# mLSTM heads: one gate group goes ahead of the samples' inter-chunk products, the next two move up by a place, and none stays between the state products and the turned head rows

## The chip, the cores and the metric

The kernel runs on one core of a Trainium2 chip. The metric is device time in microseconds (us). A core has five engines that run their own instruction streams and meet through semaphores: TensorE (PE in the profile; PEld is its weight load), VectorE (DVE), ScalarE (ACT), GpSimd (POOL) and SyncE (SP). SyncE and GpSimd issue the DMA transfers here. TensorE's clock has two levels, 1.2 and 2.4 GHz; the profile gives the granted clock as a share of the upper one.

## The reference, cut to what matters

One layer of a decoder is run for a prompt of 256 tokens and for 8 samples of 4 tokens each (288 tokens in all). One combined input projection feeds an mLSTM mixer of 4 heads x 128 and a sparse attention; both are gated, merged and projected, and a mixture of 32 experts follows. The change lies in the mLSTM heads. For one chunk of one head:

```python
s = jnp.einsum('bhtd,bhsd->bhts', q_, k_) * w
num = jnp.einsum('bhts,bhsd->bhtd', s, v_) + w_inter[..., None] * jnp.einsum('bhvk,bhtk->bhtv', C, q_)
den = jnp.sum(s, axis=-1) + w_inter * jnp.einsum('bhk,bhtk->bht', n, q_)
h = num / jnp.maximum(jnp.abs(den), jnp.exp(-m_row))[..., None]
...
C_new = wc[..., None, None] * C + jnp.einsum('bhs,bhsv,bhsk->bhvk', ws, v_, k_)
n_new = wc[..., None] * n + jnp.einsum('bhs,bhsk->bhk', ws, k_)
```

The samples start from a state C that is read from memory (the inter-chunk product `C q` is theirs alone here); the prompt starts from zero. The sigmoid gates on the merged branches (`ga`, `gb`) and on the mLSTM output (`mo`) are further columns of the same input projection.

## The kernel before, in words

The program is one instruction stream per engine, in an order written out by hand. The layer goes through stages that are divided by barriers: the input projection with the four mLSTM heads as its last part, four rounds of attention, the output projections with the router, and the experts.

The columns of the gates (`GATE_CHUNKS`, chunks 2 to 6 of the projection, each of four groups) are not computed in one go. A gate group (`gate_groups(1)`, by way of `col_group`) is 8 matmuls of 128 x 128 weights on 288 tokens, and depends on nothing but its weights; groups are put between the steps of the heads, where TensorE would otherwise wait. `HEAD_GATES` says how many stand at each of five places of a head (one each; in head 3 none at the last). ScalarE takes each group out with a sigmoid, in the same order as TensorE fills them. One group is done ahead of the heads.

A head `h` runs on TensorE in this order: turn k to rows (`krow`), spread the decay row (`M`), scores (`S`), a gate group, turn the samples' old state (`CT`, two halves, which ScalarE copies to `CTh`), intra-chunk products (`num`), the samples' inter-chunk products with the old state (`numI`, which wait for ScalarE's copies), a group, their sum over the samples' blocks (`numIT`), a group, the products for the new state (`Cp`, `Cs` twice, `ns`; they wait for VectorE's `state_ops`), a group, the turned head rows (`hmT`), a group.

TensorE fills PSUM banks in two rings of four, `v` (emptied by VectorE) and `s` (emptied by ScalarE). `fill` waits until the bank's last content, four fills ago, is drained.

VectorE follows: normalise the intra-chunk rows, copy `numI` out (`inter_rows`), combine with `numIT` (`head_rows`), scale v and the weights for the state (`state_ops`), copy `Cp`, update the eight samples' states from `Cs` and `ns` (`new_state`), and multiply `hmT` by its gate.

SyncE loads the weight chunks of the projection (`load`: it waits for the last group of the chunk that lay in the same slot) and in the same queue stores each head's new state (`store_state`, two transfers after `new_state`). After head 3 it also issues the stores of `n_prompt` and `n_sample`. GpSimd loads the old state of heads 2 and 3 once a stored one has left its buffer, and the first round's cache and window rows once the last two gate chunks are filled.

After head 3 comes the barrier: each engine drains, adds to `stage_left`, and waits until all five have done so (GpSimd adds its share early):

```python
def barrier(eng, who):

    n = barriers[who] = barriers.get(who, 0) + 1
    eng.drain().then_inc(sem("stage_left"), 1)
    eng.wait_ge(sem("stage_left"), 5 * n)
```

Of the kernel before, what the change touches and what calls it, by code (L numbers as in the profile page):

```python
# [55 lines left out]
HEAD_GATES = [(1, 1, 1, 1, 1), (1, 1, 1, 1, 1), (1, 1, 1, 1, 1), (1, 1, 1, 1, 0)]  # L56
# [89 lines left out]

def program(nc, a, outs):
    _, CC = constants()
    ncols = max(e for _, e in CC.values())
    (y_prompt, y_sample, kv_prompt, kv_sample, win_prompt, win_sample,  # L150
     C_prompt, n_prompt, m_prompt, C_sample, n_sample, m_sample) = outs
    ctx = ExitStack()
    with ctx:
# [5 lines left out]
        def sem(name):  # L159
            if name not in names:  # L160
                names[name] = ctx.enter_context(nc.semaphore(name))
            return names[name]
# [12 lines left out]
        def K(name, rows=P, lo=0, hi=None):  # L175
            b, e = CC[name]
            return C[0:rows, b + lo:(b + hi if hi is not None else e)]
# [42 lines left out]
        def fill(pe, ring, tag):  # L220
            n = len(tags[ring])
            tags[ring].append(tag)
            if n >= 4:
                pe.wait_ge(sem(f"{ring}_drained"), n - 3)
            return (bank_v if ring == "v" else bank_s)[n % 4]

        def filled(ring, ins):
            ins.then_inc(sem(f"{ring}_filled"), 1)
# [8 lines left out]
        def after(eng, ring, tag):  # L237

            n = len(tags[ring]) - 1 - tags[ring][::-1].index(tag)
            eng.wait_ge(sem(f"{ring}_drained"), n + 1)  # L240
# [187 lines left out]
        def ze(i, n, c, w):  # L428
            return zr[0:n, i, c:c + w]
# [884 lines left out]
        def _(pe):  # L1314
            def mm(out, l, r, first, last):
                return pe.matmul(out, l, r, start=first, stop=last)  # L1316

            def tr(out, in_):
                n = in_.shape[0]
                return pe.transpose(out, in_, ident[0:n, 0:n])  # L1320
# [85 lines left out]
            def col_group(c, m):  # L1406
                col_open(c, m)
                for t in range(8):
                    col_step(c, m, t)
# [7 lines left out]
            def gate_groups(count):  # L1417
                for _ in range(count):
                    col_group(*next(groups))
# [99 lines left out]
            for h in range(MH):  # L1519
                q_, k_ = mq[:, h, :], mq[:, 4 + h, :]  # L1520
                b = fill(pe, "v", ("krow", h))
                for i, (o, n) in enumerate(TILES):
                    last = tr(b[0:n, o:o + P], k_[:, o:o + n])
                filled("v", last)
                b = fill(pe, "v", ("M", h))
                filled("v", mm(b[:, 0:NTOK], K("head_row", 4, h * P, (h + 1) * P), gM[0:4, :], True, True))
                b = fill(pe, "v", ("S", h))
                mm(b[:, 0:256], k_[:, 0:128], q_[:, 0:256], True, True)
                mm(b[:, 256:384], k_[:, 128:256], q_[:, 128:256], True, True)
                filled("v", mm(b[0:32, 384:416], k_[:, 256:288], q_[:, 256:288], True, True))  # L1530
                gate_groups(HEAD_GATES[h][0])
                pe.wait_ge(sem(f"state_C_{h % 2}"), 16 * (h // 2 + 1))
                for half in range(2):
                    b = fill(pe, "s", ("CT", h, half))
                    for j in range(4):
                        bb = half * 4 + j
                        last = tr(b[:, j * P:(j + 1) * P], C0h[:, h % 2, bb * P:(bb + 1) * P])
                    filled("s", last)
                after(pe, "v", ("S", h))
                b = fill(pe, "v", ("num", h))  # L1540
                S_ = STt[:, h % 2, :]
                one = K("one")
                v_ = [ze(i, n, ZV + h * MD, MD) for i, (o, n) in enumerate(TILES)]
                mm(b[:, 0:128], S_[:, 0:128], v_[0], True, True)
                mm(b[:, 128:129], S_[:, 0:128], one, True, True)
                mm(b[:, 129:257], S_[:, 128:256], v_[0], True, False)
                mm(b[:, 129:257], S_[:, 256:384], v_[1], False, True)
                mm(b[:, 257:258], S_[:, 128:256], one, True, False)
                mm(b[:, 257:258], S_[:, 256:384], one, False, True)
                mm(b[0:32, 258:386], S_[0:32, 384:416], v_[2], True, True)  # L1550
                filled("v", mm(b[0:32, 386:387], S_[0:32, 384:416], one[0:32, :], True, True))
                after(pe, "s", ("CT", h, 1))
                b = fill(pe, "v", ("numI", h))
                for j in range(2):
                    for c in range(4):
                        bb = 4 * j + c
                        mm(b[32 * c:32 * c + 32, j * P:(j + 1) * P], q_[:, 256:288], CTh[:, h % 2, bb * P:(bb + 1) * P], True, True)
                filled("v", mm(b[0:32, 256:264], q_[:, 256:288], n0T[:, h:32:4], True, True))
                gate_groups(HEAD_GATES[h][1])
                pe.wait_ge(sem("inter_rows"), h + 1)  # L1560
                b = fill(pe, "v", ("numIT", h))
                mm(b[0:32, 0:128], K("own_batch", P, 0, 32), numI[:, h % 2, 0:128], True, False)
                filled("v", mm(b[0:32, 0:128], K("own_batch", P, 32, 64), numI[:, h % 2, 128:256], False, True))

                gate_groups(HEAD_GATES[h][2])
                pe.wait_ge(sem("state_ops"), h + 1)
                kr = krow[:, h % 2, :]
                b = fill(pe, "v", ("Cp", h))
                mm(b[:, 0:128], vw[:, h % 2, 0:128], kr[:, 0:128], True, False)
                mm(b[:, 0:128], vw[:, h % 2, 128:256], kr[:, 128:256], False, True)  # L1570
                mm(b[0:1, 128:256], WT[:, h % 2, 255:256], kr[:, 0:128], True, False)
                filled("v", mm(b[0:1, 128:256], WT[:, h % 2, 383:384], kr[:, 128:256], False, True))
                for half in range(2):
                    b = fill(pe, "v", ("Cs", h, half))
                    for j in range(4):
                        bb = half * 4 + j
                        last = mm(b[:, j * P:(j + 1) * P], vwb[0:32, h % 2, bb * P:(bb + 1) * P], kr[0:32, 256:384], True, True)
                    filled("v", last)
                b = fill(pe, "v", ("ns", h))
                filled("v", mm(b[0:8, 0:128], wsb[0:32, h % 2, :], kr[0:32, 256:384], True, True))  # L1580

                gate_groups(HEAD_GATES[h][3])
                pe.wait_ge(sem("head_rows"), h + 1)
                b = fill(pe, "v", ("hmT", h))
                for i, (o, n) in enumerate(TILES):
                    last = tr(b[:, o:o + n], hrw[0:n, h % 2, o:o + P])
                filled("v", last)
                gate_groups(HEAD_GATES[h][4])
# [227 lines left out]
        def _(ve):  # L1816
# [51 lines left out]
            def row_chunk(c):  # L1868
                _, w_, zc = ROW_CHUNKS[c]
                for i, (o, n) in enumerate(TILES):  # L1870
                    b = got(("row", c, i))
                    if i < 2:
                        tt(zr[0:n, i, zc:zc + w_], b[0:n, 0:w_], rowbias[0:n, zc:zc + w_], add, VD)
                        continue
                    parts = quarters(w_)
                    for j, (c0, cw) in enumerate(parts):
                        tt(zr[0:n, i, zc + c0:zc + c0 + cw], b[32 * j:32 * j + n, 0:cw], rowbias[0:n, zc + c0:zc + c0 + cw], add,
                           VD if j == len(parts) - 1 else None)
# [830 lines left out]
```

## Time and profile before

| | us |
|---|---|
| median of 3 runs | 1452.84 |
| lowest and highest | 1452.40, 1453.09 |
| the profiled execution: its time | 1451.59 |
| the profiled execution: its span | 1449.5 |

The profile is one execution, taken by the hardware profiler; its times count from the start of the span. Busy time of a matmul is modelled at its end, so single matmuls overlap in a timeline; the chain of waits gives the pieces without overlap. Idle time of an engine is put down to what released it. A fp32 matmul shows as two records or more (a gate group of 8 matmuls is "x16").

### The profile page before, as it was taken

Reading aid. Unit: us, or ns where it says so; the run is one execution under the profiler, and the core shown is the slowest. Engines: PE = TensorE matmul, PEld = TensorE weight load, DVE = VectorE, ACT = ScalarE, POOL = GpSimd, SP = SyncE. Lnnn points to the kernel's source line nnn. Section 1 sums busy time; section 2 is a strip of 40 time slices with the busy share of each in tenths; the row PEclk is TensorE's granted clock in tenths of the full one; section 3 lists DMA queues with packets and bytes.
Section 4 is the critical chain, followed back from the end, with each engine's and each line's share of the span. In section 5 each row is a group of like instructions: output and inputs, shape, how many; then the busy total and the mean of one; then the engine's idle time right before and its main releaser. Section 6 shows DMA issues by size and latency. Waiting matters only on the chain.

```text
span 1449.5 us, 21927 instructions
## 1 busy us (share of the span) xinstructions
PE 1372.4 (95%) x8470; PEld 655.7 (45%) x8470; DVE 631.1 (44%) x1574; ACT 324.2 (22%) x599; POOL 83.8 (6%) x127
## 2 busy tenths in 40 slices
PE   4999999999999999999999999999999999999997
PEld 2467677777776533333333333333333333333333
DVE  1275444478774764443333233422343233323343
ACT  3013322266640241111111111111111111111110
POOL 2201000222202200000000000000000000000000
PEclk9899999999999999999999999999999999999999
DMA  9877843444617879999999999999999999999996
GB/s 337 297 263 248 329 137 111 165 147 147 219 45 260 333 294 427 427 428 427 428 428 428 428 428 427 428 428 428 428 428 428 428 427 428 428 428 428 428 428 256
DMA packets 65224, 502.01 MB, mean 346 GB/s; under 512 B 6372, under 2 KB 12440, under 8 KB 40331
## 3 DMA queue, kind: packets, MB, share of 16 engines
q1 hardware_dynamic: 54708, 463.07, 77.3%
q0 software_dynamic: 10464, 38.23, 7.7%
q8 instruction: 34, 0.56, 0.2%
q14 instruction: 18, 0.15, 0.0%
HBM read 495.71 MB, written 9.15 MB: 348 GB/s over the span
## 4 chain that ended last, share of the span: by engine, by line
PE 51%; DMA 40%; DVE 3%; ACT 2%; issue 2%; SPq 0%; POOL 0%; DVEq 0%; ACTq 0%; POOLq 0%
DMA arena<-in_w_gu 39%; PE bank_v L1316 34%; PE bank_s L1316 15%; PE bank_s L1320 2%; DVE arena L1823 1%; ACT arena L2321 1%; DMA arena<-in_w_ada 1%; DVE arena L1835 1%; DMA x_rows<-in_x_sample 1%; ACT arena L1204 0%; ACT x_rows L2321 0%; PE bank_v L1320 0%; ACT L2321 0%; DVE arena L1827 0%; DVE arena L1838 0%
## 5 line engine op out<-in xcount | busy, mean ns | idle before, releaser
L1316 PE MATMUL bank_v<-arena 128*64 128x512 f32 (+16 forms) x4908 | 815.6, 467 | 40.6 <-DMA arena<-in_w_gu 27.4
L1316 PEld LDWEIGHTS bank_v<-arena 128*64 128x64 f32 (+8 forms) x4908 | 335.2, 136 | 504.7 <-issue 369.0
L1316 PE MATMUL bank_s<-arena 128*64 128x512 f32 (+4 forms) x2024 | 421.8, 497 | 7.4 <-ACT arena L1204 6.4
L1316 PEld LDWEIGHTS bank_s<-arena 128*64 128x64 f32 (+3 forms) x2024 | 180.0, 142 | 191.8 <-issue 136.0
L1087 DVE TENSOR_SCALAR arena<-bank_v 128x512 f32<-128x512 f32 x32 | 22.1, 692 | 401.5 <-PE bank_v L1316 401.5
L1076 DVE TENSOR_TENSOR arena<-bank_v,arena 128x512 f32<-128x512 f32 x128 | 82.5, 686 | 122.7 <-PE bank_v L1316 122.7
L1201 ACT ACTIVATE arena<-arena 128x512 f32<-128x512 f32 x31 | 19.5, 630 | 374.2 <-DVE arena L1087 374.2
L1320 PEld LDWEIGHTS bank_s<-const_tables,arena 128*128 128x128 f32 (+3 forms) x601 | 70.7, 169 | 49.0 <-issue 33.3
L1320 PE MATMUL bank_s<-const_tables,arena 128*128 128x128 f32 (+3 forms) x601 | 91.9, 284 | 0.7 <-DVE arena L1823 0.4
L1081 DVE TENSOR_TENSOR x_rows<-x_rows,arena 128x512 f32<-128x512 f32 x128 | 82.8, 688 | 2.2
L1823 DVE TENSOR_TENSOR arena<-bank_v,arena 32x128 f32<-32x128 f32 (+10 forms) x125 | 47.2, 377 | 60.1 <-PE bank_v L1316 35.7
L1820 DVE COPY arena<-bank_v 128x256 f32<-128x256 f32 (+15 forms) x118 | 36.5, 309 | 71.4 <-PE bank_v L1316 53.1
L2321 ACT ACTIVATE arena<-bank_s 128x512 f32<-128x512 f32 (+7 forms) x119 | 52.1, 438 | 38.7 <-PE bank_s L1320 32.0
L1823 DVE TENSOR_TENSOR arena<-arena 128x1 f32<-128x1 f32 (+20 forms) x156 | 53.7, 344 | 11.2 <-ACT arena L2321 6.0
L1259 POOL TENSOR_TENSOR arena<-arena,x_rows 128x256 f32<-128x256 f32 x2 | 1.4, 722 | 934.5 <-ACT arena L2321 934.5
L1207 ACT ACTIVATE arena<-bank_s 128x288 f32<-128x288 f32 x31 | 12.8, 411 | 188.1 <-PE bank_s L1320 188.1
L2321 ACT ACT_TABLE_LOAD x27 | 34.6, 1283 | 37.5 <-DVE arena L1823 17.8
L1209 ACT ACTIVATE arena<-bank_s 128x512 f32<-128x512 f32 x31 | 18.5, 597 | 98.7 <-PE bank_s L1316 98.7
L1201 ACT ACT_TABLE_LOAD x31 | 39.8, 1283 | 0.7 <-ACT arena L2321 0.2
L2553 POOL DMA_INDIRECT arena<-in_cache_nsa_kv,arena x32 | 30.6, 956 | 94.6 <-PE bank_v L1316 53.7
L1175 ACT ACTIVATE arena<-bank_s 128x512 f32<-128x512 f32 x32 | 19.1, 597 | 66.4 <-PE bank_s L1316 66.4
L2321 ACT ACTIVATE arena<-bank_s,arena 128x288 f32<-128x288 f32 x28 | 14.0, 501 | 86.0 <-PE bank_s L1316 85.8
(131 smaller groups left out, 664.5 us busy)
## 6 DMA issues: line engine op xcount, KB each, us to landing
arena<-in_w_gu SPq DMA_DIRECT2D x128, 2048.0 KB, 24.1
arena<-in_w_dn SPq DMA_DIRECT2D x64, 2048.0 KB, 21.6
arena<-in_w_ada SPq DMA_DIRECT2D x12, 2048.0 KB, 11.7
arena<-in_w_in SPq DMA_DIRECT2D x10, 2048.0 KB, 10.2
arena<-in_state_win_kv POOLq DMA_DIRECT2D x8, 512.0 KB, 7.3
arena<-in_w_out SPq DMA_DIRECT2D x2, 2048.0 KB, 19.2
out_win_sample<-in_state_win_kv POOLq DMA_DIRECT2D x1, 4064.0 KB, 27.0
x_rows<-in_x_prompt POOLq DMA_DIRECT2D x4, 512.0 KB, 8.4
```

What stands on the lines that cost most here:

```text
L1076: ins = ve.tensor_tensor(cb[0:n, half, :], ebank(2 + half)[0:n, :], gate2[0:n, i // 2, half * 512:half * 512 + 512], mul)
L1081: ins = ve.tensor_tensor(x[0:n, i, hs], x[0:n, i, hs], cb[0:n, half, :], add)
L1087: ve.tensor_scalar(gbuf, ebank(0)[:, :], 7.0, None, mn).then_inc(sem("g_ready"), 1)
L1175: se.activation(xr[:, :], ebank(5)[:, :], ACT.Copy).then_inc(sem("rows_copied"), 1)
L1201: se.activation(sgb, gbuf, ACT.Sigmoid, scale=1.702).then_inc(sem("sigmoid_ready"), 1)
L1209: se.activation(yb[:, :], ebank(4)[:, :], ACT.Copy).then_inc(sem("y_drained"), 1)
L1316: return pe.matmul(out, l, r, start=first, stop=last)
L1320: return pe.transpose(out, in_, ident[0:n, 0:n])
L1820: v(ve.tensor_copy(out, in_), name)
L1823: v(ve.tensor_tensor(out, p, q, op), name)
L2321: s(se.activation(out, in_, f, **kw), name)
L2553: pool.indirect_dma_start(out=pts[r % 2][:, m, :], out_offset=None, in_=rows, in_offset=bass.IndirectOffsetOnAxis(idx_u[:, 8 * r + m:8 * r ...
```

## The change

In each head the group of the second place goes ahead of the wait for `CT` and of `numI`; the third place is now between `numI` and `numIT`, the fourth between `numIT` and the state products, and the place between the state products and the turned head rows is gone. The number of groups, their order, ScalarE's stream and all other streams are unchanged.

```diff
                 filled("v", mm(b[0:32, 386:387], S_[0:32, 384:416], one[0:32, :], True, True))
+                gate_groups(HEAD_GATES[h][1])
                 after(pe, "s", ("CT", h, 1))
                 b = fill(pe, "v", ("numI", h))
...
                 filled("v", mm(b[0:32, 256:264], q_[:, 256:288], n0T[:, h:32:4], True, True))
-                gate_groups(HEAD_GATES[h][1])
+                gate_groups(HEAD_GATES[h][2])
                 pe.wait_ge(sem("inter_rows"), h + 1)
                 b = fill(pe, "v", ("numIT", h))
...
-                gate_groups(HEAD_GATES[h][2])
+                gate_groups(HEAD_GATES[h][3])
                 pe.wait_ge(sem("state_ops"), h + 1)
...
                 filled("v", mm(b[0:8, 0:128], wsb[0:32, h % 2, :], kr[0:32, 256:384], True, True))

-                gate_groups(HEAD_GATES[h][3])
                 pe.wait_ge(sem("head_rows"), h + 1)
                 b = fill(pe, "v", ("hmT", h))
```

## Rows read from the trace of the kernel before

**Rows 1.** The page: TensorE's busy time, share and instructions; its clock in 40 slices.
```profile
PE 1372.4 (95%) x8470; PEld 655.7 (45%) x8470; DVE 631.1 (44%) x1574; ACT 324.2 (22%) x599; POOL 83.8 (6%) x127
...
PEclk9899999999999999999999999999999999999999
```

**Rows 2.** Waits of TensorE, 160 to 290 us: total, times, longest.
```profile
PE bank_v L1316 <- ACT x_rows L2321: 2.9, 4, 0.7
```

**Rows 3.** Timeline of TensorE, heads 1 and 3: start, us, instructions, [idle before].
```profile
205.12 0.64 PE L1316 MATMUL bank_v<-x_rows,arena 128*32 128x128 f32 x16 [0.71 <-ACT x_rows L2321]
...
258.88 4.15 PE L1316 MATMUL bank_s<-arena 128*128 128x288 f32 x16
```

**Rows 4.** Chain of waits, head 1, in order of time: start, us, what.
```profile
205.12 0.67 PE bank_v L1316 x16
...
210.41 4.08 PE bank_s L1316 x16
214.49 3.33 PE bank_v L1316 x26
```

**Rows 5.** Chain of waits from the last gate group to the first round.
```profile
278.92 4.08 PE bank_s L1316 x16
283.00 0.41 PE bank_v L1320 x3
...
284.02 0.03 DVEq L247
...
284.10 1.97 PE bank_s L1316 x32
286.06 3.41 PE bank_v L1316 x52
```

**Rows 6.** Timeline of VectorE, head 1 (state operations) and head 3 (updates).
```profile
213.03 1.21 DVE L1823 TENSOR_TENSOR arena<-arena 32x1024 f32<-32x1024 f32 x1
...
277.85 3.40 DVE L1832 SCALAR_TENSOR_TENSOR arena<-arena,bank_v 128x128 f32<-128x128 f32 x9 [0.52 <-PE bank_v L1316]
```

**Rows 7.** Timeline of SyncE's queue: loads of the fourth and last gate chunk.
```profile
162.23 0.37 SPq L2632 DMA_DIRECT2D arena<-in_w_in  x1
...
221.10 0.58 SPq L2632 DMA_DIRECT2D arena<-in_w_in  x1
```

**Rows 8.** DMA issues, these two loads: count, KB each, us to landing.
```profile
arena<-in_w_in SPq DMA_DIRECT2D x1, 2048.0 KB, 30.6
...
arena<-in_w_in SPq DMA_DIRECT2D x1, 2048.0 KB, 11.3
```

**Rows 9.** Timeline of SyncE's queue: first and last of head 3's four stores.
```profile
281.34 0.36 SPq L2643 DMA_DIRECT2D out_C_prompt<-arena  x1
...
282.70 0.51 SPq L2643 DMA_DIRECT2D out_n_sample<-arena  x1
```

**Rows 10.** The barrier's line, SyncE's drain: duration in ns, start in us.
```profile
L247 SPq DRAIN  x1: 205/205/205, 283.3 to 283.3; - x1
```

**Rows 11.** Timeline of TensorE, the first 60 us and the last matmuls.
```profile
15.00 4.67 PE L1320 MATMUL bank_s<-const_tables,x_rows 128*128 128x128 f32 x24 [7.42 <-DVE x_rows L1827]
...
26.48 1.93 PE L1316 MATMUL bank_v<-arena 128*32 128x256 f32 x32
31.96 3.64 PE L1316 MATMUL bank_v<-arena 128*32 128x256 f32 x32 [3.55 <-DMA arena<-in_w_ada]
...
39.36 20.83 PE L1316 MATMUL bank_v<-arena 128*128 128x512 f32 x101 [2.42 <-DVE arena L1823]
...
1441.58 0.64 PE L1316 MATMUL bank_v<-arena 64*32 64x256 f32 x8
```

**Rows 12.** Windows: stretch, its length, busy us, granted clock, DMA share, GB/s.
```profile
31.00:31.10 0.10, 0.00 (x0) 0.00 (x0) 0.00 (x0) 0.00 (x0) 0.00 (x0) 0.53 0.99 369
44.60:44.80 0.20, 0.20 (x2) 0.18 (x1) 0.00 (x0) 0.00 (x0) 0.20 (x1) 0.85 1.09 365
1444.10:1444.20 0.10, 0.00 (x0) 0.00 (x0) 0.00 (x0) 0.00 (x0) 0.00 (x0) 0.61 1.19 492
```

## The prediction

> **What bounds the kernel now.** I read the page first. TensorE is busy for 95% of the span, and its granted clock is 0.9 or more in all slices but one early one [rows 1]; so the question is which microseconds TensorE loses around the four heads, and to whom. Its waits from 160 to 290 us answer that: four waits for ScalarE's copy of the turned state, 2.9 us in all, and nothing else that repeats [rows 2]. The timeline of head 1 shows where: behind the intra-chunk products TensorE sits idle for 0.71 us and starts `numI` at 205.12, when the second of ScalarE's two copies is there [rows 3]. The chain of waits prices the pieces of a head: `numI` 0.67, a gate group 4.08, the state products 3.33 us, and `numIT` 0.54 (from 205.12 + 0.67 + 4.08 = 209.87 to 210.41) [rows 4]. TensorE sets the pace, and the edit can win four idle gaps and no more. At the end of head 3 the picture is another: after the last group and the turned rows comes a barrier that all five engines must reach before TensorE goes on at 284.10 [rows 5].
>
> **What the change removes.** The group ahead of `numI` ends 4.08 us after the intra-chunk products. ScalarE copies the state before it turns to that group, and was 0.71 us late; so the copies are done 3.4 us before TensorE asks. All four gaps go: 4 x 0.71 = 2.84 us.
>
> **What it moves at no cost.** Between `numI` and `numIT`, and between `numIT` and the state products, there is still one group each, so what these cover is covered as before. The tighter of the two: VectorE needs from the end of `numIT` (210.41) to the end of its last preparing operation (213.03 + 1.21 = 214.24) 3.83 us [rows 4, 6], against a group of 4.08. The 0.25 us of slack stays.
> The banks: a bank is refilled four fills later, so the turned rows need that of `Cp`, whose copies come ahead of VectorE's 3.40 us of state updates, thus before 277.85, while the state products run to 278.92 [rows 5, 6]. The updates themselves end at 281.25, 2.33 us after the products. In heads 0 to 2 the group in the last place (4.08) covers that.
> SyncE's and GpSimd's queues: the weights of the fourth gate chunk were asked for by 162.6 us [rows 7] and took 30.6 [rows 8], so they are there at 193.2. Their first group, the second movable one of head 1, moves ahead by two gaps and `numIT` (1.96 us) from 210.41 to about 208.4; it doesn't wait. The state stores, and behind them the load of the last gate chunk on SyncE and the next state on GpSimd, move back by at most 3.4 us (4.08 less the gaps won so far). That load was issued at 221.10 [rows 7] and took 11.3 us [rows 8]; its first group opens head 3, at 258.88 [rows 3] less three gaps, 256.8: over 20 us of cover.
>
> **Where it costs: the end of head 3.** Before, the fourth group and the turned rows stood between the state products and the barrier. Now the group stands ahead, and nothing covers the tail. The new end is put together from the old times. One group more ahead of head 3's products, four gaps less: all that hangs on them moves by 4.08 - 2.84 = +1.24 us. VectorE's last update, 281.25 before, ends at 282.49. Then two engines still have to reach the barrier.
> VectorE has one product left; from the fill of the turned rows (283.00 + 0.41) to its drain at 284.05 it took 0.64 us [rows 5]. So it is there at 283.1.
> SyncE may issue the stores of head 3 only now: four in a row, from 281.34 to 282.70 + 0.51 = 283.21 [rows 9], and its drain, 0.21 us, at 283.3 [rows 10]. It is there 2.26 us after VectorE's last update. Before, that was 283.51, and the barrier opened only at 284.05, when VectorE had drained [rows 5]; SyncE's issues cost nothing. Now they are last: 282.49 + 2.26 + 0.05 = 284.80, against 284.10. Head stage: **+0.70 us**, the four gaps included.
>
> **What a longer wait does to TensorE.** The turned rows end at 278.92 + 1.24 + 0.41 = 280.57, so TensorE is idle for 4.2 us up to 284.80, where it was 0.70. Two idle stretches of the trace tell what may follow. In one, TensorE stopped at 28.41 and waited 3.55 us for weights [rows 11]; its granted clock fell to 0.50, the 1.2 GHz level, at 31.0, 2.6 us into the idle time [rows 12]. In the other, behind the last matmul at 1442.22 [rows 11], it fell 1.9 us later, at 1444.1 [rows 12]. (An idle stretch of 7.42 us ahead of 15.00 carries no fall in the records; but the 24 turns behind it took 0.19 us each [rows 11], where three turns in the head stage take 0.41 [rows 5], so I don't read it as a clock that held.) 4.2 us is longer than both waits, so I expect the clock to fall before the rounds begin.
> The price is read twice. The same 32 matmuls took 1.93 us at 2.4 GHz and 3.64 us behind the first fall: 1.71 us lost. And dense work from 39.36 on [rows 11] ran low until about 44.66, inside the slice that shows 0.85 [rows 12]: 5.30 us at (3.64 - 1.93) / 3.64 = 0.47 lost, 2.49 us. On the chain after the barrier TensorE's own pieces follow one another without a wait [rows 5], so such a loss is paid in full. I take the middle, **2.1 us**; below it lies nothing (the clock holds), above it 2.49.
> The Trainium skill ("TensorE: Matmul & The Clock Gate", section "HAM oscillation — how this bites in real kernels") warns of idle gaps between bursts, after which the next burst starts at the lower clock; by that rule too the sum is 1455.6, and 1453.5 if it did not hold here. The trace agrees: the clock fell within the 3.55 us gap.
>
> **Does the rest pass it on?** The expert weights stream to the end, but by the code the loads of expert 1 wait until TensorE has filled expert 0's products, so the stream is tied to TensorE and shifts with it. The window rows of the first round, asked for when the last gate group is filled, start earlier; TensorE waits for none of them in the trace, so nothing is won.
>
> **Sum.** +1.24 - 0.54 (284.05 less 283.51, the slack that SyncE had) = +0.70; with the clock +2.1: **+2.8 us**. On the profiled execution (span 1449.5, time 1451.59) that gives a span of 1452.3 and a time of 1454.4; the median of the runs shown is 1.25 us above that execution, so 1452.84 + 2.8 = **1455.6 us**. About 0.2%, 2.9 us here, is what a measurement of this kernel can tell from no change; the forecast lies just inside it.
>
> **The rivals.**
> Clock holds, tail shows: +0.70, 1453.5 us. For it: the trace has no fall at a wait for other engines, only at one for weights and at the end. Against it: 1.9 and 2.6 us of idle time were enough.
> The other side, SyncE is not last: with quicker issues VectorE's 283.1 would open the barrier, -0.9, 1451.9 us; with no tail at all -2.84, 1450.0. It decides once SyncE needs under 1.56 us after VectorE's last update (284.05 - 282.49) instead of 2.26. Against it: the four issues alone take 1.87 us [rows 9].
> A new wait in each head, the state products starting late: if VectorE came 0.5 us later to its operations behind `numIT`, it would outrun the slack of 0.25 by 0.25 in each of four heads, +1.0 on top of 2.8, 1456.6 us. Against it: what it does between `numI` and `numIT` lies below a whole group.
> The change not doing what it says, the gap staying ahead of `numI`, would need ScalarE to reach the copies after the group; in its stream they come first. I leave that no chance of its own.
>
> **How the numbers follow.** Tail and clock 0.75, clock holds 0.14, other side 0.06, new wait 0.05. The first case has its own range of 1454.8 to 1456.5: a loss from 1.3 to 2.9 us, some 0.4 beyond either row, since a fall may come at another point of the wait. It straddles the border at 1455.75; 0.42 of its 0.75 lie below. Within 0.2%: 0.42 + 0.14 + 0.04 of the other side = 0.60; slower: 0.33 + 0.05 = 0.38; faster: 0.02, the rest of the other side. The range from 1453.1 to 1456.7 takes in the clock that holds and leaves out the other side.
>
> **What would show it.** Right: no wait of TensorE ahead of `numI`; the state products without a new wait; SyncE's drain the last at the barrier, some 0.7 us later than 284.05; TensorE idle for about 4.2 us there; a granted clock under 1.00 in the slices after it, and the first matmuls of the rounds near twice as long. Wrong: VectorE last at the barrier, a granted clock of 1.00 from 280 to 295 us, or a gap that is still there ahead of `numI`.

## The result, and the profile of the changed kernel

The changed kernel takes 1456.46 us (median of 7 runs, 1454.25 to 1461.61), beside 1452.84 us (7 runs, 1451.82 to 1454.07) for the kernel before: a ratio of 1.0029, 95% interval 1.0017 to 1.0040. It is slower: the medians lie 3.6 us apart (0.25%), the ratio says 0.29%. Two later comparisons of the same pair gave 1.0037 (1.0025 to 1.0048) and 1.0044 (1.0031 to 1.0057), with medians 5.3 and 6.1 us apart. The profiled execution took 1455.70 us, with a span of 1453.5 us.

The page, first TensorE's row and then its clock in 40 slices, looks like the old one [rows 1]:

```profile
PE 1370.4 (94%) x8470; PEld 655.6 (45%) x8470; DVE 631.0 (43%) x1574; ACT 324.2 (22%) x599; POOL 83.8 (6%) x127
...
PEclk9999999999999999999999999999999999999999
```

The same 8470 instructions are as busy as before; a slice of 36 us is too wide for what happened. TensorE's waits from 160 to 295 us (total, times, longest) answer to [rows 2]:

```profile
PE bank_s L1316 <- SPq L247: 4.0, 1, 4.0
PE bank_v L1316 <- DMA arena<-in_w_ada: 2.3, 1, 2.3
```

The four waits for ScalarE's copies, 2.9 us, are gone. In their place stands one wait of 4.0 us, released by SyncE at the barrier's line. (The wait for `in_w_ada` lies ahead of the heads and varies from execution to execution; the change doesn't touch it.) TensorE's timeline shows the start of `numI` in head 0 and the end of head 3, against [rows 3, 5]:

```profile
174.06 4.15 PE L1316 MATMUL bank_s<-arena 128*128 128x288 f32 x16
178.13 0.64 PE L1316 MATMUL bank_v<-x_rows,arena 128*32 128x128 f32 x16
...
277.09 3.49 PE L1316 MATMUL bank_v<-arena 128*128 128x128 f32 x26
280.51 0.61 PE L1320 MATMUL bank_v<-const_tables,arena 128*128 128x128 f32 x3
285.16 3.50 PE L1316 MATMUL bank_s<-const_tables,arena 128*64 128x128 f32 x32 [4.04 <-SPq L247]
288.49 1.91 PE L1316 MATMUL bank_v<-const_tables,arena 128*64 128x128 f32 x32
```

`numI` follows its group without a gap. State products and turned rows follow each other, then TensorE waits 4.04 us, and the first 32 matmuls of the rounds take 3.50 us; the chain of before has them at 1.97 [rows 5]. Who was last is in the rows of the barrier's line (duration of each drain in ns, its start):

```profile
L247 DVEq DRAIN  x1: 17/17/17, 283.7 to 283.7; - x1
L247 SPq DRAIN  x1: 206/206/206, 284.9 to 284.9; - x1
```

VectorE is there 1.2 us before SyncE. The chain of waits (start, us, what) says why, against [rows 5, 9, 10]:

```profile
282.57 0.34 DVE arena L1832
...
282.99 0.37 SPq L2643
...
283.41 0.43 SPq L2643
...
283.88 0.44 SPq L2643
...
284.35 0.49 SPq L2643
...
284.91 0.21 SPq L247
285.11 0.04 issue
285.16 3.50 PE bank_s L1316 x32
288.66 3.41 PE bank_v L1316 x52
```

From VectorE's last update it goes through four DMA issues and a drain of SyncE's, none of which lay on it before. The windows (stretch, length, busy us of PE, PEld, DVE, ACT and POOL, granted clock, DMA share, GB/s) show the clock:

```profile
275.00:280.00 5.00, 5.00 (x34) 3.98 (x32) 2.92 (x8) 0.50 (x1) 1.62 (x2) 1.00 0.18 32
280.00:285.00 5.00, 1.12 (x8) 0.50 (x6) 3.12 (x9) 0.00 (x0) 0.00 (x0) 0.65 0.64 226
285.00:290.00 5.00, 4.84 (x60) 4.84 (x62) 0.99 (x6) 1.53 (x4) 0.00 (x0) 0.67 0.28 76
290.00:295.00 5.00, 5.00 (x79) 4.54 (x76) 4.09 (x11) 2.27 (x5) 0.37 (x1) 1.00 0.00 0
281.40:281.60 0.20, 0.00 (x0) 0.00 (x0) 0.17 (x1) 0.00 (x0) 0.00 (x0) 0.78 1.18 451
```

It is low within the wait, and still low in the first part of the rounds. The last line dates the fall: 0.78 in a stretch that goes from 1.00 to 0.50 puts it at about 281.5, only 0.4 us after the last turned row ended (280.51 + 0.61 = 281.12). That comes back below.

Where the 4.0 us between the two profiled spans lie can be read off starts in TensorE's timelines:

| stretch | before | after | difference |
|---|---|---|---|
| start to the decay row of head 0 (165.52; 165.80) | 165.52 | 165.80 | +0.28 |
| heads and barrier (to 284.10; 285.16) | 118.58 | 119.36 | +0.78 |
| first matmuls of the rounds (to 292.66; 295.26) | 8.56 | 10.10 | +1.54 |
| all that follows | 1156.84 | 1158.24 | +1.40 |

The second and third are the change: +2.3 us. The last lies behind work that the change doesn't touch; most of it is VectorE's wait for `mod_rows` at the output projections, here

```profile
DVE arena L1820 <- DMA arena<-mod_rows: 7.9, 1, 7.9
```

and 6.7 us before. In the other two profiles of the changed kernel, e9 and e11 below, that wait is 7.0 us; what follows the first rounds is as long there (1158.74 and 1158.32), but with a fall of the clock between 506 and 515 us that this profile doesn't have. So the +1.40 is not counted as the change's. But +2.3 us is less than the 3.6 to 6.1 us between medians: one profile doesn't hold the whole loss. This is what the experiments had to find.

### The profile page after: what moved, and what is told of

Read it like the earlier page. It is cut to its first block, busy times and chain, and to the rows that moved or that the text cites. A ratio compares the mean times of both kernels' runs of the same rounds, so it can differ in the third digit from the quotient of the medians.

```text
span 1453.5 us, 21927 instructions
## 1 busy us (share of the span) xinstructions
PE 1370.4 (94%) x8470; PEld 655.6 (45%) x8470; DVE 631.0 (43%) x1574; ACT 324.2 (22%) x599; POOL 83.8 (6%) x127
## 4 chain that ended last, share of the span: by engine, by line
PE 47%; DMA 44%; DVE 4%; ACT 2%; issue 2%; POOL 0%; SPq 0%; DVEq 0%; ACTq 0%; POOLq 0%
DMA arena<-in_w_gu 40%; PE bank_v L1316 30%; PE bank_s L1316 14%; PE bank_s L1320 2%; DVE arena L1823 2%; DMA arena<-mod_rows 1%; ACT arena L2321 1%; DMA arena<-in_w_in 1%; DVE arena L1835 1%; DMA x_rows<-in_x_sample 1%; DMA arena<-in_w_ada 1%; DVE arena L1832 0%; ACT arena L1204 0%; DVE x_rows L1823 0%; POOL arena L2547 0%
## 5 line engine op out<-in xcount | busy, mean ns | idle before, releaser
L1207 ACT ACTIVATE arena<-bank_s 128x288 f32<-128x288 f32 x31 | 12.8, 412 | 188.1 <-PE bank_s L1320 188.1
L2321 ACT ACTIVATE arena<-arena 128x256 f32<-128x256 f32 (+18 forms) x55 | 28.7, 521 | 19.7 <-DVE arena L1823 14.8
```

The costliest lines, as they stand in the source:

```text
L2321: s(se.activation(out, in_, f, **kw), name)
```

## The experiments

The first theory is the prediction's: what is lost is lost at the end of head 3, by the tail and the clock behind the wait, and heads 0 to 2 only win their gaps. Its rival, which came up with the result: in heads 0 to 2 the state products and the turned rows, now back to back, let the clock fall as well. Each run stands against the kernel before on the same chip:

| run | median us (runs) | before, median us | difference | ratio, 95% interval |
|---|---|---|---|---|
| e1_warm | 1458.64 (12) | 1453.66 | +5.0 | 1.0028 (1.0019 to 1.0036) |
| e2_sp_early | 1455.80 (12) | 1453.66 | +2.1 | 1.0009 (0.9999 to 1.0018) |
| e3_heads_0_to_2 | 1453.28 (12) | 1453.66 | -0.4 | 0.9999 (0.9987 to 1.0010) |
| e4_split | 1450.79 (12) | 1453.66 | -2.9 | 0.9981 (0.9972 to 0.9990) |
| e5_head_3 | 1457.86 (9) | 1452.79 | +5.1 | 1.0035 (1.0022 to 1.0048) |
| e7_rows_behind_group | 1450.84 (12) | 1452.79 | -2.0 | 0.9984 (0.9976 to 0.9993) |
| e8_back_to_back | 1453.84 (12) | 1452.79 | +1.1 | 1.0003 (0.9993 to 1.0014) |
| e9_after_again | 1458.09 (10) | 1452.79 | +5.3 | 1.0037 (1.0025 to 1.0048) |
| e10_group_between | 1455.72 (11) | 1452.77 | +3.0 | 1.0024 (1.0014 to 1.0034) |
| e11_after_third | 1458.83 (5) | 1452.77 | +6.1 | 1.0044 (1.0031 to 1.0057) |
| e12_back_to_back_again | 1453.70 (12) | 1452.77 | +0.9 | 1.0004 (0.9994 to 1.0015) |
| e13_between_warm | 1452.87 (12) | 1452.29 | +0.6 | 1.0004 (0.9994 to 1.0015) |

Where a text below says "lost", it is the span times one minus the mean granted clock, averaged over the runs of a kernel. It counts low clock in idle time too, where it costs nothing; where TensorE is busy it is time.

**e1_warm: is it the wait at the barrier?** The changed kernel, with four matmuls into the wait:

```diff
                 filled("v", last)
+                if h == MH - 1:
+                    free = len(tags["s"])
+                    pe.wait_ge(sem("s_drained"), free - 3)
+                    for _ in range(4):
+                        mm(bank_s[free % 4][:, :], ident, C[:, 0:512], True, True)
```

> The changed kernel, with four 128x512 matmuls whose result nobody reads, issued by TensorE behind the turned rows of head 3, so that it works through most of its 4.0 us wait for the barrier. Tail-and-clock theory: SyncE is still last at the barrier and TensorE goes on some 0.8 us later than before, but the granted clock stays at 1.00; the changed kernel's first 32 matmuls of the rounds go back from 3.50 us to about 1.97, and the time is that of before plus 0.7 us (1453.5), with the narrow spread of before. Rival theory, the loss comes later (transfers behind the second barrier that land later because all was shifted): about 1456, as the changed kernel, since these are shifted all the same.

The fall at the barrier is gone, as TensorE's timeline shows (the 32 matmuls of the rounds take 1.97 us again), but the time hardly moved, and the profile has a fall elsewhere: the last group of head 2 took 5.84 us instead of 4.15.

```profile
250.16 3.49 PE L1316 MATMUL bank_v<-arena 128*128 128x128 f32 x26
253.59 0.61 PE L1320 MATMUL bank_v<-const_tables,arena 128*128 128x128 f32 x3
254.13 5.84 PE L1316 MATMUL bank_s<-arena 128*128 128x288 f32 x16
...
285.73 3.70 PE L1316 MATMUL bank_s<-const_tables 128*128 128x512 f32 x8
289.86 1.97 PE L1316 MATMUL bank_s<-const_tables,arena 128*64 128x128 f32 x32 [0.43 <-SPq L247]
```

As it stood, the run was a miss for the first theory and the first sign of the second.

**e2_sp_early: is SyncE the last one?** The changed kernel, with SyncE's share of the barrier added ahead of its stores of head 3:

```diff
+            left_early(sp, "sp")
             store_state(sp, out_of, 3)
             out_of(n_prompt[0], npr[0:1, :, :], "rows_stored")
             out_of(n_sample[0], n0s[0:8, :, :], "rows_stored")
-            barrier(sp, "sp")
```

> The changed kernel, but SyncE adds its share to the barrier before the stores of head 3 instead of behind them; the stores go out as early as they did. Tail-and-clock theory: VectorE is last at the barrier now, TensorE goes on 1.4 us earlier than in the changed kernel (283.7 instead of 285.16) and is idle for about 2.6 us instead of 4.0. If the clock holds: 0.9 us below before (1451.9). If it falls as after 2.6 and 1.9 us of idle time in the trace of before: about 2 us more, 1454. Rival theory, loss later: within 1 us of the changed kernel's 1456.5 less 1.4, that is about 1455.

```profile
284.87 0.61 PE L1320 MATMUL bank_v<-const_tables,arena 128*128 128x128 f32 x3
288.09 3.60 PE L1316 MATMUL bank_s<-const_tables,arena 128*64 128x128 f32 x32 [2.61 <-DVEq L247]
```

VectorE now opens the barrier and TensorE waits 2.61 us instead of 4.04. The clock still falls, just before the rounds: the 32 matmuls take 3.60 us. The run stands 2.1 us above the kernel before, where the changed kernel stood at 3.6 to 6.1. So SyncE's four issues were on the path. But the time is nearer to the rival's 1455 than to the 1454 of tail and clock, and 12.0 us are lost against 7.9 before, about twice the term for the barrier; this profile, too, has a fall behind head 2.

**e3_heads_0_to_2, e5_head_3: the change in parts.** The new order only for `moved` heads, `h < MH - 1` in the one and `h == MH - 1` in the other:

```diff
+                moved = h < MH - 1
+                if moved:
+                    gate_groups(HEAD_GATES[h][1])
                 after(pe, "s", ("CT", h, 1))
...
-                gate_groups(HEAD_GATES[h][1])
+                gate_groups(HEAD_GATES[h][2 if moved else 1])
...
-                gate_groups(HEAD_GATES[h][2])
+                gate_groups(HEAD_GATES[h][3 if moved else 2])
...
-                gate_groups(HEAD_GATES[h][3])
+                if not moved:
+                    gate_groups(HEAD_GATES[h][3])
                 pe.wait_ge(sem("head_rows"), h + 1)
```

> The change in heads 0 to 2 alone; head 3 keeps the old places, with its group between state products and turned rows. Tail-and-clock theory: three gaps of 0.71 us are won and nothing is lost, VectorE is last at the barrier as before, the clock holds: 2.1 us below before, 1450.7. Rival theory (the gaps are not worth their idle time, or the loss comes from any shift): 1452.8 or more.

> The change in head 3 alone; heads 0 to 2 keep the old places. Work at full clock (span times mean granted clock): one gap of 0.71 us won, the group's 4.08 us moved ahead of a tail that now shows, SyncE last: 4.08 - 0.71 - 0.54 = +2.8 us. Lost to the clock: the fall in the wait for the barrier, 1.5 to 2.5 us. First theory (tail and barrier clock are all): together +4.3 to +5.3, about 1458. Second theory (state products and turned rows back to back let the clock fall too, by about 0.8 us a head): the same here within a microsecond, as only head 3 has them and the barrier wait follows at once.

By the prediction's terms head 3 alone costs 0.70 + 2.1 + 3 x 0.71 = +4.9 us (it wins one gap, not four); it measured +5.1. When the clock falls in it, windows of e5's profile show; the last turned row ends at 283.44 there:

```profile
279.50:283.40 3.90, 3.90 (x30) 2.92 (x29) 2.00 (x7) 0.50 (x1) 1.62 (x2) 1.00 0.49 133
283.40:283.50 0.10, 0.04 (x1) 0.00 (x0) 0.10 (x1) 0.00 (x0) 0.00 (x0) 1.00 0.99 410
283.50:283.60 0.10, 0.00 (x0) 0.00 (x0) 0.10 (x1) 0.00 (x0) 0.00 (x0) 0.50 0.60 246
```

It is at the lower level within 0.1 us of the last turned row, behind 3.9 us in which TensorE was busy throughout, and stays there through the wait of 4.04 us.

Heads 0 to 2 alone should win 3 x 0.71 = 2.1 us; they won 0.4, with an interval that takes in zero. What was left was to find where 1.7 us of three closed gaps had gone.

**e7_rows_behind_group: a group put back between.** e3 with the moved heads' last group ahead of the turned rows instead of behind them:

```diff
-                if not moved:
-                    gate_groups(HEAD_GATES[h][3])
+                gate_groups(HEAD_GATES[h][4 if moved else 3])
                 pe.wait_ge(sem("head_rows"), h + 1)
...
-                gate_groups(HEAD_GATES[h][4])
+                if not moved:
+                    gate_groups(HEAD_GATES[h][4])
```

> As the run with the change in heads 0 to 2 alone, but there the group of the last place stands between the state products and the turned rows, so these are not back to back. First theory (order inside the heads is free): as that run, 0.1 us under before. Second theory (back to back they let the clock fall): work at full clock as in that run, 2 to 3 us under before, and the loss to the clock back from 10.4 to the 7.9 us of before; about 2.5 us under before, 1451.

-2.0 us, with an interval of 1.0 to 3.5 us faster: the three gaps' worth of 2.1 is there. Lost to the clock: 7.1 us (standard error 0.3) where the kernel before on its chip has 8.0, against 10.4 (0.9) in e3, where it has 7.9.

**e8_back_to_back, e12_back_to_back_again: the two next to each other, alone.** The kernel before, where in heads 0 to 2 the group between them is moved behind the turned rows:

```diff
-                gate_groups(HEAD_GATES[h][3])
+                if h == MH - 1:
+                    gate_groups(HEAD_GATES[h][3])
                 pe.wait_ge(sem("head_rows"), h + 1)
...
+                if h < MH - 1:
+                    gate_groups(HEAD_GATES[h][3])
                 gate_groups(HEAD_GATES[h][4])
```

> The kernel before, with one thing changed in heads 0 to 2: the group between state products and turned rows stands behind the turned rows, next to the group of the last place. No gap is won and the end of head 3 is as before; VectorE's work is covered by two groups. First theory (order inside the heads is free): no change, within 0.5 us of before. Second theory: work at full clock unchanged, 2.5 us more lost to the clock (0.8 in each of three heads on average; a single execution shows some falls of 1.7 us, at full work, right behind the turned rows): 2.5 us over before.

> The kernel before with the group between the state products and the turned head rows of heads 0 to 2 moved behind the rows, run a second time. First theory: no difference from the kernel before. Second theory: lost to the clock, it goes up by up to 2.5 us at unchanged span times clock; the first time it was 0.9 with an error of 0.8. A second value near 0.9 would mean that putting the two next to each other costs clock only sometimes, or less when the group behind them is followed by a second one, as it is here.

+1.1 and +0.9 us, both times with an interval that takes in zero; lost 9.0 (0.7) against 8.0 (0.4), and 8.6 (0.7) against 8.1 (0.4). The sign is the second theory's, the size is less than half of the 2.5 us that it expected, and not settled by these two.

**e9_after_again, e11_after_third, e10_group_between: the same question in the changed kernel.** The first two are the changed kernel as it is; the third moves one line of it:

```diff
                 filled("v", mm(b[0:8, 0:128], wsb[0:32, h % 2, :], kr[0:32, 256:384], True, True))

+                gate_groups(HEAD_GATES[h][4])
                 pe.wait_ge(sem("head_rows"), h + 1)
...
                 filled("v", last)
-                gate_groups(HEAD_GATES[h][4])
```

> The changed kernel, once more, beside the others on one chip. Work at full clock 0.7 us over before. First theory: lost to the clock 2.1 us more than before, 2.8 in all. Second theory: the barrier's 1.5 to 2.1 and 2.5 in heads 0 to 2, 4 to 4.6 us more than before, 4.7 to 5.3 in all.

> The changed kernel with one line moved: the last group of heads 0 to 2 stands between the state products and the turned head rows instead of behind the rows; head 3 stays as changed, its tail and the wait at the barrier too. If only the wait at the barrier costs clock (the prediction's theory), nothing differs from the changed kernel: the same time within 1 us, some 4 us above the kernel before. If the state products and turned rows back to back in heads 0 to 2 let the clock fall in part of the executions (second theory), span times one minus the granted clock falls by about 2.5 us, to some 10 us, while span times clock stays: about 2 us faster than the changed kernel, 1455.5 to 1456 us where the kernel before has 1453.

> The changed kernel as it is, for comparison on the same chip: both theories expect some 4 us more than the kernel before, nearly all of it in span times one minus the granted clock (about 12 us against 8).

On one chip, e11 stands 6.1 us above the kernel before and e10 3.0: a group between state products and turned rows of heads 0 to 2 is worth 3.1 us there by the medians (e11 has five runs only; by the means it is 2.3, standard error 1.0). Lost to the clock: 12.8 us (0.9) in e11, 11.1 (0.8) in e10. One way in which the loss comes about is to be seen in the profile of e9, end of head 2, in the timeline and in the windows; the two other profiles of the same kernel have no fall at this place:

```profile
247.69 3.49 PE L1316 MATMUL bank_v<-arena 128*128 128x128 f32 x26
251.11 0.61 PE L1320 MATMUL bank_v<-const_tables,arena 128*128 128x128 f32 x3
251.65 5.84 PE L1316 MATMUL bank_s<-arena 128*128 128x288 f32 x16
```

```profile
247.70:251.60 3.90, 3.90 (x30) 3.00 (x29) 1.96 (x6) 0.50 (x1) 0.00 (x0) 1.00 0.00 0
251.90:255.10 3.20, 3.20 (x8) 2.21 (x8) 1.93 (x6) 0.00 (x0) 0.00 (x0) 0.50 0.11 32
255.60:258.00 2.40, 2.40 (x12) 1.74 (x11) 0.08 (x1) 0.42 (x1) 0.00 (x0) 1.00 0.50 142
```

TensorE is busy in every microsecond of it, and right behind the products and turns the clock goes to 0.50, the 1.2 GHz level, and comes back; the group pays 5.84 - 4.15 = 1.7 us. The same place of e10, timeline and windows:

```profile
245.16 3.49 PE L1316 MATMUL bank_v<-arena 128*128 128x128 f32 x26
248.58 4.15 PE L1316 MATMUL bank_s<-arena 128*128 128x288 f32 x16
252.56 1.03 PE L1320 MATMUL bank_v<-const_tables,arena 128*128 128x128 f32 x6
```

```profile
245.20:248.50 3.30, 3.30 (x27) 2.64 (x26) 1.42 (x5) 0.50 (x1) 0.00 (x0) 1.00 0.00 0
248.70:252.50 3.80, 3.80 (x16) 2.98 (x17) 2.08 (x6) 0.00 (x0) 0.00 (x0) 1.00 0.07 21
```

**e13_between_warm: the barrier once more, with the other cause taken away.** e10 with the four matmuls of e1:

> The run with the last group of heads 0 to 2 between the state products and the turned rows, with four further matmuls of 128x512 put behind the turned rows of head 3, into TensorE's wait at the barrier; their product is used by nobody. That kernel without them stood 3.0 us above the kernel before in the means. The prediction's term for the clock at the barrier is 2.1 us: if it is real in most executions, the four matmuls give it back, less some 0.4 us that they may hold the barrier up: 0.9 to 1.4 us above the kernel before. If the fall at the barrier is not what costs (the head-3 loss would then be the +0.70 us tail and something unnamed), the time stays 3 us above.

```profile
279.65 3.70 PE L1316 MATMUL bank_s<-const_tables 128*128 128x512 f32 x8
283.77 1.97 PE L1316 MATMUL bank_s<-const_tables,arena 128*64 128x128 f32 x32 [0.42 <-SPq L247]
```

+0.6 us instead of +3.0: the four matmuls give back 2.4 us (standard error 0.9 by the means), about the prediction's term for the clock at the barrier (2.1), and what remains is about its tail (0.70). Now the miss of e1 can be read in part: between e1 (+5.0) and e13 (+0.6) lies the place of the group in heads 0 to 2 (and another chip, each with its own kernel before), and lost to the clock is 12.0 us (0.6) in the one and 7.6 (0.4) in the other.

**e4_split: the gap closed without moving a group.** The kernel before, where the group behind `numI` is cut in two, two of its steps ahead of `numI` and six behind it:

```diff
+                cm = next(groups)
+                col_open(*cm)
+                for t in range(2):
+                    col_step(*cm, t)
                 after(pe, "s", ("CT", h, 1))
...
-                gate_groups(HEAD_GATES[h][1])
+                for t in range(2, 8):
+                    col_step(*cm, t)
```

> The kernel before, with the group of the second place split: two of its eight matmul pairs (1.02 us) stand ahead of the wait for the copied state and of the inter-chunk product, six (3.06 us) behind it; all other groups stay where they were, in all four heads. Tail-and-clock theory: the gaps of 0.71 us are covered in all four heads and the tail of head 3 stays covered: 2.8 us below before, 1450.0. If two are too few to cover the copies, or six too few to cover VectorE's work ahead of the sum over blocks, a wait is left at one of the two places and the gain is smaller. Rival theory (gaps not worth their idle time): 1452.8.

-2.9 us by the medians, about the 2.84 of the four gaps; in its profile the stretch of heads and barrier is 2.4 us shorter than before (116.20 against 118.58). e4 and e7 beat the kernel before, by 0.19% and 0.16%, and with it the changed one.

## Why the prediction was off

**The gaps (-2.84): right.** No wait ahead of `numI` is left; e4, which does nothing else, measured -2.9, or 2.4 in the profile's stretch.

**The tail (+0.70 for the head stage): right.** SyncE came last, 2.20 us after VectorE's last update (282.57 + 0.34 = 282.91, to 285.11) where 2.26 were forecast; the stage grew by 0.78. The rival "SyncE is not last" fell, and e2 shows the price of it.

**The clock at the barrier (+2.1): the size right, the reason only in part.** Idle 4.04 us (4.2 forecast), 3.50 instead of 1.97 us behind it in the profile (1.5 lost), 2.4 given back in e13, and head 3 alone at +5.1 against 4.9. The rival in which the clock holds fell. But the prediction read the fall as that of an idle TensorE, 1.9 to 2.6 us into the wait. Six profiles have the wait (the changed kernel, e2, e5, e9, e10, e11), and all six have the fall, counted from the last turned row at 0.4, 2.6, 0.1, 2.7, 1.5 and 0.3 us: in three of them hardly any idle time had passed. A late one is e9's, in windows; the last turned row ended at 283.32:

```profile
283.40:285.90 2.50, 0.00 (x0) 0.00 (x0) 2.03 (x6) 0.00 (x0) 0.00 (x0) 1.00 0.53 187
286.00:287.30 1.30, 0.00 (x0) 0.00 (x0) 0.00 (x0) 0.00 (x0) 0.00 (x0) 0.50 0.75 210
```

In the three early ones the state products and turned rows of head 3, back to back as well, are what ran right ahead of the fall (e5's windows above). The wait has its share: with a dense group in its place, behind heads 0 to 2, the fall is in 3 of 24 places below, and with e1's and e13's matmuls in neither profile. No run kept the wait and put a group between the two in head 3, so which of them costs the 2.1 us is open, and that the size came out owes something to luck.

**What it moves at no cost: this step failed.** For heads 0 to 2 the prediction looked at covers, banks and queues, found one group between each pair of steps, and costed the new order at nothing. It is true that no new wait came; but the place between state products and turned rows was emptied there too, and what the group had covered was not a wait but the clock. Four comparisons turn on this place, by their medians: 1.6 us (e3 less e7), 3.1 (e11 less e10), 4.4 (e1 less e13) and 1.0 (e8 and e12 against the kernel before); the first and third go over two chips, each run against its own kernel before. By the means they are 1.6, 2.3, 3.9 and 0.9 us, with standard errors of 0.5 to 1.0. Lost to the clock in the same comparisons: 3.4, 1.7, 3.6 and 0.7 us more where the place is empty, with errors of 0.6 to 1.2; the rest, span times granted clock, differs by -1.9, +0.6, +0.3 and +0.2, with errors of 0.4 to 0.9 (the -1.9 of e3 less e7 has no explanation). Without this term the sum holds: e10 has +3.0 where the prediction has +2.8. With it the changed kernel stands at 3.6 to 6.1. The time of 1456.46 us lies inside the range given, but on the far side of the border at 0.2% that the forecast stood just short of. That it came within 0.9 us of the forecast is partly luck: the later two comparisons are 2.5 and 3.3 us beyond it.
The Trainium skill ("TensorE: Matmul & The Clock Gate", section "HAM oscillation — how this bites in real kernels") ties such falls to idle gaps between bursts. The falls at the barrier agree with that where they came 1.5 to 2.7 us into the wait (e2, e9, e10). Those within 0.4 us of the last turned row, and the fall behind head 2 in e9, at 3.90 us busy out of 3.90 ahead of it, do not, and there the measurement decides.

**What stays open.** Eight profiles have the two back to back in heads 0 to 2; three of them (e1, e2, e9) show the fall behind head 2, none one behind head 0 or 1, and the six others with a group between show none. That is 3 x 1.7 / 8 = 0.6 us an execution, less than the comparisons give, so where most of the loss sits is not shown. Falls between 485 and 515 us, in work that the change doesn't touch, stand in six of the eight (eight falls in all) and in two of the six (two falls); at a similar price that would be another 1.7 x (8/8 - 2/6) = 1.1 us an execution, an estimate, but whether they belong to it was not tried. Why one execution falls behind head 2 and the next one doesn't was not found either, nor why the four comparisons range from 1.0 to 4.4 us: e1's four matmuls left the changed kernel's time nearly where it was (+5.0 beside 3.6 to 6.1), and in e13 the same four gave back 2.4.

## What to carry to other kernels

A step that keeps TensorE at a dense matmul between two stretches of small ones can be worth its place even when no wait hides behind it: before closing gaps by moving dense work, see which small stretches come to lie next to each other, and at which barrier the last dense step stood in front. Put the moved work where it closes the gap and leaves the covers standing (a part of a group was enough in e4). And where a median moves more than the profile's stretches explain, compare the mean granted clock over all runs, not the one profile. A fall of the clock next to a wait is not yet a fall because of it: look how far into the wait it came, and what ran ahead.

## What was not expected of the hardware

The granted clock fell to 0.50 behind 3.9 us of uninterrupted state products and turned rows (247.70 to 251.60 in e9), with no idle time at all, and came back within the next group, at a price of 1.7 us. At the barrier it fell 0.1 to 2.7 us after the last turned row; behind a wait of 2.61 us (e2) the 32 matmuls took 3.60 us, against 3.50 behind one of 4.04. Four 128x512 matmuls whose product nobody reads, 3.70 us of work in a wait, made e10 2.4 us faster (e13); in the changed kernel itself (e1) the same four made no clear difference.
